# Four scheduling edits in a two-block network: compression input, output banks, norm totals and the last spread

## The diff under test

Four places change. The first rounding of the compression input moves ahead of a chunk's split in ScalarE's list, and VectorE clears that tile's padding without waiting for it. The wo and w_out tiles alternate over four PSUM banks each instead of two, with waits loosened to match. In the first norm TensorE totals the last tile's squares by itself and adds them in PSUM, the gate totals are split in two halves around this and around the spread, and VectorE does the low part of a tile between the two operations of the next one. The final norm is spread once, into one bank, which ScalarE copies and VectorE reads after it.

```diff
--- before.py
+++ after.py
@@ -496,7 +496,7 @@
             return (aux[0], aux[1], aux[2]) if e == 0 else (aux[3], lin[0][:, 1, :], lin[1][:, 1, :])
 
         def wo_bank(k, x):
-            return aux[x] if k == 1 else lin[x][:, 0, :]
+            return aux[x] if k % 2 else lin[x][:, 0, :]
 
         def turn_bank(i):
             return aux[1] if i < QT - 1 else lin[0][:, 1, :]
@@ -806,33 +806,39 @@
                 for m in range(2):
                     for x in range(2):
                         j = 4 * c + 2 * m + x
-                        if c > 1 or m:
-                            eng.wait_ge(s_wo_out, j - 1)
-                        else:
-                            eng.wait_ge(s_wo_out, x + 1)
+                        eng.wait_ge(s_wo_out, j - 3)
                         wo_tile(c, m, x).then_inc(s_chunk if m and x else s_wo, 1)
 
             def w_out_tile(j, ks=None, before=None):
-                return group(eng, (j // 2) % 2, (j % 2) * P, 256, KD, lin_outs(j % 2, TB1),
+                return group(eng, (j // 2) % 2, (j % 2) * P, 256, KD, [(out_bank(j), TB1[0])],
                              lambda k, t0, n: yhi[:, k, t0:t0 + n], lambda k, t0, n: ylo[:, k, t0:t0 + n], ks, before)
             for j in range(2):
-                eng.wait_ge(s_wo_out, 15 + j)
+                eng.wait_ge(s_wo_out, 13 + j)
                 w_out_tile(j, range(KD - 1), rows_ready(START["out"], 2, then=lambda k: eng.wait_ge(s_ylo, k + 1)))
             for j in range(2):
                 w_out_tile(j, range(KD - 1, KD), lambda k: eng.wait_ge(s_ylo, k + 1)).then_inc(s_chunk if j else s_out_tile, 1)
             for j in range(2, KD):
                 ready = rows_ready(START["out"] + j // 2, 2) if j % 2 == 0 else None
-                eng.wait_ge(s_out_out, j - 1)
+                if j >= 4:
+                    eng.wait_ge(s_out_out, j - 3)
                 w_out_tile(j, before=ready).then_inc(s_chunk if j % 2 else s_out_tile, 1)
 
-            for c in range(N_GATE):
+            def gate_total(c):
                 eng.wait_ge(s_gate_sum, c + 1)
                 for j in range(2):
-                    ins = eng.matmul(aux[0][:, 2 * c + j:2 * c + j + 1], gate_acc[:, c, P * j:P * j + P], ones[:, 0:1],
+                    ins = eng.matmul(aux[c // 2][:, 2 * c + j:2 * c + j + 1], gate_acc[:, c, P * j:P * j + P], ones[:, 0:1],
                                      start=True, stop=True)
-            ins.then_inc(s_gate_tot, 1)
-            norm_total_pe(eng, n1, TB1, KD)
+                return ins
+
+            eng.wait_ge(n1.added, KD - 2)
+            total_columns(eng, ssum, TB1, lambda j: aux[2], last=False)
+            gate_total(0)
+            eng.wait_ge(n1.squared, KD)
+            total_columns(eng, sq[:, (KD - 1) % 2, :], TB1, lambda j: aux[2], first=False).then_inc(n1.total, 1)
+            gate_total(1).then_inc(s_gate_tot, 1)
             norm_spread_pe(eng, n1, TB1)
+            gate_total(2)
+            gate_total(3).then_inc(s_gate_tot, 1)
 
             def cin_tile(c, g, ks=None, before=None):
                 return group(eng, c % 2, g * P, 256, KD, cin_outs(c, g), x_hi, x_lo, ks,
@@ -1006,7 +1012,6 @@
             total_columns(eng, ssum, TB1, lambda j: aux[2], last=False)
             eng.wait_ge(n4.squared, KD)
             total_columns(eng, sq[:, (KD - 1) % 2, :], TB1, lambda j: aux[2], first=False).then_inc(n4.total, 1)
-            norm_spread_pe(eng, n4, TB1, bank=3)
             norm_spread_pe(eng, n4, TB1)
 
         @block.scalar
@@ -1060,8 +1065,8 @@
                 act(cmp_th[0:2 * NC, :], hid_tok[0:2 * NC, :], ACT.Tanh, scale=0.5).then_inc(s_cmp_th, 1)
 
             chunk_lands_and_splits(eng, START["proj"] + 2)
+            compression_input_high(0)
             chunk_lands_and_splits(eng, START["proj"] + 3)
-            compression_input_high(0)
             keys_high_parts(1)
             eng.wait_ge(s_gates, 2)
             act(sq[0:24, 0, 0:T1], sq[0:24, 0, 0:T1], ACT.Tanh, scale=0.5).then_inc(s_gate_th, 1)
@@ -1163,8 +1168,8 @@
                         eng.wait_ge(s_chunk, START["out"] + c + 1)
                     if j >= 2:
                         eng.wait_ge(n1.added, max(j - 2, 1))
-                    act(sq[:, g, 0:T1], lin[g][:, 0, 0:T1], ACT.Square, scale=0.5).then_inc(n1.squared, 1)
-                    act(m_a[:, j, :], lin[g][:, 0, 0:T1], ACT.Copy, scale=0.5).then_inc(s_out_out, 1)
+                    act(sq[:, g, 0:T1], out_bank(j), ACT.Square, scale=0.5).then_inc(n1.squared, 1)
+                    act(m_a[:, j, :], out_bank(j), ACT.Copy, scale=0.5).then_inc(s_out_out, 1)
             norm_root_act(eng, n1, TB1, D)
 
             chunk_lands_and_splits(eng, START["cin"] + 1)
@@ -1318,7 +1323,7 @@
             for k in range(KD - N_LAST_POOL, KD):
                 act(res[:, k, META:T2], res[:, k, META:T2], ACT.Copy, scale=norm_c[:, 2, k:k + 1])
             eng.wait_ge(n4.spread, 1)
-            act(rstd[:, 0:T1], aux[3][:], ACT.Copy).then_inc(s_rstd, 1)
+            act(rstd[:, 0:T1], aux[2][:], ACT.Copy).then_inc(s_rstd, 1)
             for k in range(KD - N_LAST_POOL):
                 eng.wait_ge(s_final, k + 1)
                 eng.dma_start(out_t[P * k:P * k + P, :], res[:, k, META:T2]).then_inc(s_out, 16)
@@ -1436,9 +1441,10 @@
                             if (g, r, a1) != (1, 1, 1):
                                 own.up(ins)
                 ins.then_inc(s_cin, 1)
-                eng.wait_ge(s_cin_hi, src + 1)
+                eng.wait_ge(s_cin, src + 1)
                 own.up(ts(cin_parts[src][:, :, 0, 2 * NC:64], cin[:, :, 0, 0:64 - 2 * NC], 0.0, None, ALU.mult))
                 own.settle()
+                eng.wait_ge(s_cin_hi, src + 1)
                 tt(cin_parts[src][:, :, 1, 0:2 * NC], cin[:].rearrange("p a g j -> p a (g j)"),
                    cin_parts[src][:, :, 0, 0:2 * NC].bitcast(F32), ALU.subtract).then_inc(s_cin_lo, 1)
 
@@ -1626,12 +1632,20 @@
                 eng.wait_ge(s_ada[c], 32)
                 lane_sums(gate_w[:, c % 2, :], gate_acc[:, c, :], s_gate_sum)
                 for k in (2 * c, 2 * c + 1):
-                    norm_add_dve(eng, n1, k, T1, KD)
-            eng.wait_ge(s_gate_tot, 1)
-            own.up(tt(mod[:, 16:24], aux[0][:, 0:8], bada[:, 16:24], ALU.add))
-            own.settle()
-            own.up(tt(gpost[:], gpost[:], mod[:, 16:24], ALU.mult))
+                    if k < KD - 1:
+                        norm_add_dve(eng, n1, k, T1, KD)
+
+            def post_gate(half):
+
+                ks = slice(4 * half, 4 * half + 4)
+                eng.wait_ge(s_gate_tot, half + 1)
+                own.up(tt(mod[:, 16 + ks.start:16 + ks.stop], aux[half][:, ks], bada[:, 16 + ks.start:16 + ks.stop], ALU.add))
+                own.settle()
+                own.up(tt(gpost[:, ks], gpost[:, ks], mod[:, 16 + ks.start:16 + ks.stop], ALU.mult))
+                own.settle()
+
             norm_invert_dve(eng, n1, TB1)
+            post_gate(0)
             eng.wait_ge(n1.spread, 1)
             eng.wait_ge(s_x, 48)
 
@@ -1642,11 +1656,13 @@
             for k in range(KD):
                 if k:
                     eng.wait_ge(s_x1, k)
+                if k == KD // 2:
+                    post_gate(1)
                 own.up(stt(aux[3][:], m_a[:, k, :], gpost[:, k:k + 1], aux[2][:], ALU.mult, ALU.mult))
+                if k:
+                    low_u(k - 1)
                 own.settle()
                 tt(res[:, k, META:T2], res[:, k, META:T2], aux[3][:], ALU.add).then_inc(s_x1, 1)
-                if k:
-                    low_u(k - 1)
             low_u(KD - 1)
             eng.wait_ge(n2.squared, 2)
             own.up(tt(ssum[:, META:T2], m_a[:, 0, :], m_a[:, 1, :], ALU.add))
@@ -1914,7 +1930,8 @@
                 own.leave(LH - 1)
             head(LH - 1, True)
             norm_invert_dve(eng, n4, TB1)
-            eng.wait_ge(n4.spread, 2)
+            eng.wait_ge(n4.spread, 1)
+            eng.wait_ge(s_rstd, 2)
             for k in range(KD - N_LAST_POOL):
                 stt(res[:, k, META:T2], res[:, k, META:T2], norm_c[:, 2, k:k + 1], aux[2][:],
                     ALU.mult, ALU.mult).then_inc(s_final, 1)
```

## The program it belongs to

```python
# first block
h = rms_norm(x, g_pre) * (1.0 + scale) + shift
proj = h @ w_in
q_a, kv_c, kv_s, kv_w, g_nsa, z_a, q_b, kv_b, z_b, merge = split(proj)
kc = silu(flat(blocks(kv_c) + pe) @ w_cmp_k1) @ w_cmp_k2      # compression of keys; values the same way
...                                                           # three kinds of attention, gated by sigmoid(g_nsa)
y = (sigmoid(m_a) * (o_a @ w_o_nsa) + sigmoid(m_b) * (o_b @ w_o_swa)) @ w_out
gate = c @ w_ada[:, 2 * D:] + b_ada[2 * D:]
x = x + gate * rms_norm(y, g_post)
# second block, on 16 meta tokens and x
h = h + conv_mixer(rms_norm(h, norm_w[0]))
h = h + mlstm_mixer(rms_norm(h, norm_w[1]))
return rms_norm(h, final_norm_w)[:, N_META:]
```

## Baseline

| what | value |
|---|---|
| median of 3 runs | 1523.7 us (1522.71 to 1528.69) |
| profiled execution | 1522.71 us, span 1521.0 us |
| PE busy | 1481.1 us, 97% of the span, 9414 matmuls |
| DVE, ACT, POOL busy | 48%, 35%, 39% |
| chain that ended last | PE 89%, DVE 5%, issue 2%, POOL 2%, ACT 1% |

### One profiled run, no edit

How to read it: one execution, slowest core, us unless ns; L and a number is a source line. 1 busy time by engine, 2 the same in 40 slices (tenths; PEclk the granted TensorE clock), 3 DMA queues, 4 the chain that set the end, 5 groups by cost and what they waited for, 6 DMA issues and landing times.

```text
span 1521.0 us, 24675 instructions
## 1 busy us (share of the span) xinstructions
PE 1481.1 (97%) x9414; PEld 1330.0 (87%) x9414; DVE 733.2 (48%) x1550; ACT 529.5 (35%) x947; POOL 600.1 (39%) x488
## 2 busy tenths in 40 slices
PE   5999999999999899999999999999999999999997
PEld 3778888888877899999999999998888889889886
DVE  6646666667667743324324221343623533352364
ACT  5544434443424432232232223333323322332333
POOL 5763132321354253353443444434333343433331
PEclk9999999999999999999999999999999999999998
DMA  9341111111344122322322222232222132212211
GB/s 375 112 138 56 56 57 53 61 49 56 111 154 151 56 88 83 107 83 83 110 83 83 90 92 95 83 98 66 83 88 90 62 110 83 89 63 83 84 56 56
DMA packets 23509, 139.76 MB, mean 92 GB/s; under 512 B 3353, under 2 KB 3353, under 8 KB 7586
## 3 DMA queue, kind: packets, MB, share of 16 engines
q1 hardware_dynamic: 18624, 128.46, 23.8%
q10 hardware_dynamic: 4834, 10.60, 2.1%
HBM read 136.93 MB, written 2.11 MB: 91 GB/s over the span
## 4 chain that ended last, share of the span: by engine, by line
PE 89%; DVE 5%; issue 2%; POOL 2%; ACT 1%; DMA 0%; DVEq 0%; POOLq 0%; ACTq 0%
PE lin L416 74%; PE aux L969 3%; PE aux L770 2%; PE aux L715 1%; PE aux L941 1%; PE aux L416 1%; POOL w_lo L331 1%; PE aux L773 1%; PE lin L715 1%; PE aux L747 1%; PE aux L483 1%; DMA residual<-x_t 0%; PE aux L950 0%; POOL x_lo L366 0%; PE aux L454 0%
## 5 line engine op out<-in xcount | busy, mean ns | idle before, releaser
L331 POOL TENSOR_TENSOR w_lo<-w_raw,w_hi 128x512 fp32r<-128x512 f32 x448 | 577.9, 1321 | 894.6 <-ACT w_hi L404 894.6
L416 PE MATMUL lin<-x_hi,w_hi 128*128 128x512 f32 (+2 forms) x2056 | 555.4, 324 | 12.0 <-DVE x_lo L1383 5.3
L416 PE MATMUL lin<-x_lo,w_hi 128*128 128x512 f32 (+2 forms) x2056 | 549.2, 322 | 0.0
L416 PE MATMUL lin<-x_hi,w_lo 128*128 128x512 f32 (+2 forms) x2056 | 548.9, 321 | 0.0
L416 PEld LDWEIGHTS lin<-x_hi,w_hi 128*128 128x128 f32 x2056 | 340.4, 189 | 44.3 <-issue 7.4
L416 PEld LDWEIGHTS lin<-x_hi,w_lo 128*128 128x128 f32 x2056 | 340.1, 189 | 29.7
L416 PEld LDWEIGHTS lin<-x_lo,w_hi 128*128 128x128 f32 x2056 | 339.3, 188 | 27.0 <-issue 1.0
L404 ACT ACTIVATE w_hi<-w_raw 128x1024 fp32r<-128x1024 f32 x224 | 223.9, 1049 | 116.3 <-PE lin L416 112.3
L1090 ACT ACTIVATE prob<-prob,neg_max 128x31 f32<-128x31 f32 (+6 forms) x128 | 60.2, 471 | 131.1 <-DVE neg_max L1520 131.1
L1665 DVE TENSOR_TENSOR conv_in<-conv_c_gate,lin 128x272 f32<-128x272 f32 (+1 forms) x30 | 11.6, 427 | 187.9 <-PE lin L416 187.9
L416 PE MATMUL lin<-mix,w_hi 128*128 128x512 f32 x256 | 80.6, 396 | 0.2 <-DVE mix L1865 0.2
(11 more groups left out here) (346 smaller groups left out, 1878.7 us busy)
## 6 DMA issues: line engine op xcount, KB each, us to landing
w_raw<-wstream SPq DMA_DIRECT2D x112, 1024.0 KB, 4.7
ada_shift_scale<-w_ada SPq DMA_DIRECT2D x8, 1024.0 KB, 20.3
ada_gate<-w_ada_gate ACTq DMA_DIRECT2D x4, 1024.0 KB, 5.7
residual<-x_t ACTq DMA_DIRECT2D x1, 2048.0 KB, 9.1
out_t<-residual ACTq DMA_DIRECT2D x6, 256.0 KB, 2.9
residual<-x_t SPq DMA_DIRECT2D x1, 1280.0 KB, 7.4
neg_m<-row_store ACTq DMA_DIRECT2D x4, 256.0 KB, 3.2
e_m<-row_store ACTq DMA_DIRECT2D x4, 256.0 KB, 3.2
```

The source lines that it names most:

```text
L331: eng.tensor_tensor(wlo[h][:, cols], raw[h][:, cols], whi[h][:, cols].bitcast(F32), ALU.subtract).then_inc(s_lo, 1)
L416: ins = t.matmul(o, w[half][:, c0:c0 + P], x(k, t0, cnt), start=(n == 0), stop=(n == 3 * kts - 1))
```

## Measured

The kernel needs nearly the same time, 0.27% less.

The changed kernel takes 1521.92 us (median of 22 runs, 1519.87 to 1525.86). The kernel before, run beside it, takes 1527.38 us (22 runs, 1522.71 to 1531.52). The ratio is 0.9973, with a 95% interval of 0.9965 to 0.9981: 4.1 us less (1527.38 x 0.0027), between 2.9 and 5.3. That is a real gain, and it lies within half a per cent. The two medians lie 5.5 us apart and the two means 4.5: the times of the kernel before fall into a group up to 1524.9 us (8 runs) and one from 1526.4 us on (14), so its median depends much on how many fall on either side. The forecast of 1519.4 us was 4.3 us under its starting point of 1523.7, the median of the three runs known then; it lies 2.5 us under the 1521.92 that were measured.

What follows compares the result with a forecast made beforehand. TensorE, busy 97% of the span, was taken to bound the kernel. Five terms summed to 4.6 us, from 1523.7 to 1519.1 us, stated as 1519.4 since a removed wait can return; range 1516.5 to 1522.5 us.

Steps and rivals of the forecast that it cites:

- Compression wait: Compression matmuls: their 2.1 us wait for the input's low part goes, and no weights come later; 2.0 us gained.
- Bank waits: Output tiles: the waits for a wo bank and a w_out bank, 0.6 and 0.5 us, go with four banks; 1.1 us.
- Norm totals: First norm: the last addition of squares leaves the path, but two sets of totals end hardly sooner; 0.1 us gained.
- Low part before the addition: After the first norm: first low part starts 0.63 us earlier, TensorE's wait shrinks, split gate takes some back; 0.4 us gained.
- Last spread: Final norm: one spread saves about 1.5 of 3.04 us, but VectorE waits for ScalarE's 0.60 us copy; 1.0 us gained.
- A steadier clock: Rival tested after the forecast, whole kernel: the gain is a steadier granted clock, not the edits; single-edit ratio within 0.0005 of 1.
- The fear that the gains would be eaten by later weights: VectorE's new order exceeds TensorE's 2.2 us per tile and the later split holds back the projection: 1525 us; no chance given.

Runs made afterwards that it cites:

- its variants: The changed kernel with VectorE's low part back behind the next tile's addition (0.9964), or the second convolution chunk's split moved behind two tiles (0.9983); ratios to the kernel before.

## Afterwards

### Why the prediction came close in its total and failed in its terms

The forecast was 4.3 us less, by removed waits, and 4.1 us (2.9 to 5.3) was measured, with the ratio's whole interval within half a per cent of 1. The cause is that TensorE, busy for 97% of the time, no longer stands still at three places. Two edits carry it. With the compression input's rounding ahead of the chunk's split, alone, attention started 1.8 us sooner (102.59 against 104.36) and the kernel's ratio was 0.9983 (0.9967 to 0.9998). With the output tiles over four banks, alone, wo and w_out took 85.20 instead of 86.75 us, ratio 0.9988 (0.9974 to 1.0002). Together that is 3.3 us, and the two ratios multiply to 0.9971, where the whole change has 0.9973.

That 4.3 lies so near to 4.1 is in part luck. With each term at the size that the traces give it, the sum is 1.77 + 1.55 + 0.18 - 0.60 + 0.18, about 3.1 us: two terms were forecast 1.8 us too high in all, and one 0.45 too low. The measured interval holds 3.1 as well as 4.3. As a time, 1519.4 us was 2.5 us short of the measured 1521.92; its starting point, a median of three runs, was itself 3.7 us under the 1527.38 of 22 runs.

**Compression wait, 2.0 us: nearly right in size, with one step wrong.** It said that the wait for the compression input's low part would go, and that the later split would bring no weights later, as GpSimd was busy with the chunk before. The wait went, and the split itself delayed nothing (with this edit alone, GpSimd worked from 50.70 to 61.72 us without a pause). But the weights did come later: VectorE's low part now falls beside another piece of GpSimd's, which took 2.26 us instead of 1.3, and TensorE waits 0.36 us for the fourth chunk's low part, ready at 57.97 instead of 56.93. 1.8 us came through.

**Bank waits, 1.1 us: mechanism right, size too small.** It summed the waits as the profile lists them, 0.6 and 0.5 us. It left out that a matmul is shown 0.40 us long while the next one starts after 0.23: the listed wait begins at the shown end. By starts, the two cost 0.83 and 0.75 us, and 1.55 were gained.

**Norm totals, 0.1 us: right.** From the first total to the spread it took 3.13 instead of 3.31 us.

**Low part before the addition, 0.4 us gained: wrong in sign.** The stretch from the spread to the next 48-matmul group took 22.39 instead of 21.79 us, 0.6 us lost. The failed step is that a low part which may start 0.63 us earlier ends 0.63 us earlier. It started early (492.62), but took 1.51 us instead of 0.77, since it began 0.3 us behind a GpSimd piece on weights. With GpSimd idle at that moment the same instruction took 0.77 us and the convolution started 4.36 instead of 5.10 us behind the spread; the tile that then fell beside GpSimd took 1.57. Where such a low part began 0.08 us ahead of a GpSimd piece, it took 0.76 us, and the piece 1.82 instead of 1.3. The Trainium skill, "SBUF — State Buffer", section "Who interferes with whom", says that a VectorE instruction with two SBUF inputs and a GpSimd instruction that reads SBUF exclude each other. The trace agrees: the low part reads two such tiles, and lost 0.74 and 0.80 us, less than one GpSimd piece (1.3 us). The other half of the term, the gate's second half between tiles three and four, was seen but priced too low: with the totals and gate edit alone the stretch took 22.20 instead of 21.79 us at the same clock, 0.4 us. That leaves 0.2 us for the reordering, which was to gain.

**Last spread, 1.0 us: wrong in size.** The failed step is that one spread instead of two takes 1.5 of 3.04 us away. The 3.04 us were dear by the granted clock, which fell during them: at full clock two spreads took 2.05 us and one 1.16, so that VectorE's products, behind ScalarE's copy, started 1.90 us after the spread's first matmul instead of 2.09. In the profiles of before and after it was 3.08 and 1.90 us. But the end stands 7.1 to 7.2 us behind the first output transfer in every profile, and in before's that transfer was GpSimd's tile and not VectorE's, so it came only 0.65 us sooner. At full clock two spreads put the first transfer 2.86 us after their start and one spread 2.68, 0.2 us. With this edit alone the ratio was 0.9996 (0.9979 to 1.0012).

**What no term named: the granted clock.** The two profiles differ by 2.1 us and not 4.1. Some 1.5 us of that are the changed kernel's, whose TensorE fell to 1.2 GHz after the third norm: 96 matmuls took 18.39 instead of 17.02 us, in code that didn't change. The profile of before, of its fastest run, had no such dip there. A steadier clock alone doesn't make the gain: among timed runs that list the same mean granted clock (22 of the changed kernel and 54 of the kernel before), the changed kernel's median is lower at each of the five values that both kernels have, by 1.4 to 6.2 us (at 0.992, 1524.2 us in 5 runs against 1528.2 in 10; at 0.993, 1522.6 in 4 against 1525.2 in 12). The fear that the gains would be eaten by later weights (1525 us) didn't come true: only 0.4 us of the compression wait's 2.1 returned that way.

Open stays what fills the 1 us between the traces' 3.1 and the measured 4.1, if anything does; whether the new totals help the first norm's spread to run at full clock, which would be a candidate for it (1.16 to 1.36 us in all four profiles with them, 2.07 in three of four without); and why the third norm's pause was followed by the lower clock in all three profiles of the full change and its variants and in one of five without it.

### What to carry to other kernels

Price a short TensorE wait by the distance of matmul starts across it, less the usual distance, and not by the idle time listed: here 0.55 us listed was 0.83 us paid. Before an instruction of VectorE with two SBUF inputs is moved earlier, look whether GpSimd reads SBUF at that moment, and which of the two starts first: here the later one lost up to 1.0 us. Where the tail ends in transfers, follow the first transfer back and not the last computation. Before a short group of matmuls behind a pause is priced, look at which granted clock it ran: two spreads took 3.04 us in one profile and 2.05 in another.

### What the runs showed of the hardware

VectorE and GpSimd delay each other where both read SBUF, and the one that starts later pays. The compression input's low part took 2.20 us when it began 0.1 us behind a GpSimd piece, and 1.26 us when it began 0.15 us ahead of one; that piece then took 2.26 us instead of 1.3.

TensorE's granted clock falls at a different moment of the same pause from run to run. Counted from the first norm's totals it fell 4.6 us on in the profile of before (494.15) and 2.5 us on in two kernels with the same code there (490.2 with the compression edit alone, 492.0 with four banks alone). If it falls before the eight matmuls of the spread they take 2.07 us, and if behind them 1.16. The Trainium skill, "TensorE: Matmul & The Clock Gate", section "What's actually happening", says that the gate knows two levels, set by how busy the array has been, and that what it watches doesn't restart with a kernel. The two levels and the changing moment are what these traces show. Such dips also fell into stretches without a changed instruction: with the last spread's edit alone, attention took 1.6 us longer (104.43 to 404.43, against 104.36 to 402.78), with the lower clock from 114.5 to 117.9. They are of the size of the edits, and a single profile's total can't rank them.
